# Attention by head pairs, levels of the recurrence between the turnings, key logarithm in the exponents

**Trace summary.** How to read it: one execution, slowest core, us unless ns; L and a number is a source line. 1 busy time by engine, 2 the same in 40 slices (tenths; PEclk the granted TensorE clock), 3 DMA queues, 4 the chain that set the end, 5 groups by cost and what they waited for, 6 DMA issues and landing times.

```text
span 1852.5 us, 17169 instructions
## 1 busy us (share of the span) xinstructions
PE 1459.9 (79%) x6124; PEld 620.3 (33%) x6124; DVE 405.4 (22%) x951; ACT 308.2 (17%) x561; POOL 349.7 (19%) x436
## 2 busy tenths in 40 slices
PE   4999867888488878888887299797588888888883
PEld 1433344545222222222222055554222222222221
DVE  1011377623300000000000312862300000000002
ACT  2002233411011010111110212431111111111111
POOL 2404144000011111111111234410011111111111
PEclk8999976989688898898887699799699899999987
DMA  9788600063399999999995610206399999999991
GB/s 330 256 311 321 250 1 1 2 238 120 118 383 412 416 409 406 407 419 420 417 416 225 240 61 1 91 24 249 159 389 413 408 402 417 415 394 417 418 401 72
DMA packets 96378, 521.06 MB, mean 281 GB/s; under 512 B 15372, under 2 KB 25864, under 8 KB 40272
## 3 DMA queue, kind: packets, MB, share of 16 engines
q1 hardware_dynamic: 80240, 500.19, 67.3%
q0 software_dynamic: 11904, 17.20, 2.7%
q10 hardware_dynamic: 4192, 3.11, 0.6%
HBM read 520.62 MB, written 21.30 MB: 293 GB/s over the span
## 4 chain that ended last, share of the span: by engine, by line
PE 72%; DVE 13%; issue 5%; DMA 5%; ACT 4%; POOL 1%; ACTq 0%; POOLq 0%; SPq 0%; DVEq 0%
PE ps L755 24%; PE ps L767 17%; PE ps L528 5%; PE ps L525 5%; PE ps L718 5%; DMA wt<-in_ada_w 3%; PE ps L748 3%; ACT ar L1027 2%; PE ps L761 2%; PE ps L479 2%; PE ps L582 2%; DVE ar L1507 2%; DVE ar L1504 2%; PE ps L567 1%; DVE wt L1290 1%
## 5 line engine op out<-in xcount | busy, mean ns | idle before, releaser
L755 PE MATMUL ps<-wt,ar 128*64 128x512 f32 x2080 | 464.4, 599 | 2.1 <-ACT ar L1021 2.1
L767 PE MATMUL ps<-wt,ar 128*64 128x512 f32 x1040 | 318.8, 770 | 36.9 <-DVE ar L1507 36.9
L755 PEld LDWEIGHTS ps<-wt,ar 128*64 128x64 f32 x2080 | 153.0, 139 | 302.2 <-issue 300.1
L1503 DVE TENSOR_TENSOR ar<-ar,ps 64x256 f32<-64x256 f32 x65 | 27.5, 423 | 913.7 <-ACT ar L1027 913.7
L767 PEld LDWEIGHTS ps<-wt,ar 128*64 128x64 f32 x1040 | 89.6, 172 | 222.7 <-issue 205.5
L1673 POOL COPY idsc<-ids 128x1 uint32 (+1 forms) x64 | 11.8, 184 | 758.9 <-ACT ar L1024 758.9
L761 PE MATMUL ps<-cf,ar 128*128 128x128 f32 x130 | 35.1, 356 | 145.9 <-DVE ar L1504 145.9
L528 PE MATMUL ps<-ar,wt 128*128 128x512 f32 (+1 forms) x320 | 119.5, 531 | 2.4 <-DVE ar L1128 2.4
L1021 ACT ACTIVATE ar<-ps 128x512 f32<-128x512 f32 x65 | 38.8, 597 | 478.8 <-PE ps L748 478.8
L1024 ACT ACTIVATE ar<-ps 128x512 f32<-128x512 f32 x65 | 38.8, 597 | 458.9 <-PE ps L767 458.9
L525 PE MATMUL ps<-wt,ar 128*128 128x512 f32 x224 | 97.8, 594 | 0.0
(11 more groups left out here) (271 smaller groups left out, 1232.4 us busy)
## 6 DMA issues: line engine op xcount, KB each, us to landing
wt<-in_expert_w_gate SPq DMA_DIRECT2D x65, 2048.0 KB, 9.8
wt<-in_expert_w_up SPq DMA_DIRECT2D x65, 2048.0 KB, 14.4
wt<-in_expert_w_down SPq DMA_DIRECT2D x65, 2048.0 KB, 12.1
wt<-in_ada_w SPq DMA_DIRECT2D x42, 1024.0 KB, 7.1
wt<-in_w_in SPq DMA_DIRECT2D x10, 1024.0 KB, 16.8
wt<-in_w_in SPq DMA_DIRECT2D x4, 2048.0 KB, 16.2
wt<-in_w_out SPq DMA_DIRECT2D x2, 4096.0 KB, 12.9
ar<-in_ada_w SPq DMA_DIRECT2D x6, 1024.0 KB, 16.6
```

The costliest lines, as they stand in the source:

```text
L755: ins = mm(ps[64 * u:64 * u + 64, q, :], hs[:, q, k % 4, 64 * (k // 4):64 * (k // 4) + 64], wt[:, w0 + u * 4096 + k * 512:w0 + u * 4096 + ...
L767: ins = mm(ps[64 * u:64 * u + 64, 4 + q, :], hidT[:, 2 * (j % 2) + j // 2, :], wt[:, w0 + 8192 + j * D + u * 512:w0 + 8192 + j * D + (u + ...
```

**Old kernel.**

| what | value |
|---|---|
| time, median of 3 runs | 1845.19 us (1842.52 to 1848.7) |
| the profiled execution's own time | 1854.37 us |
| its span in the profile | 1852.5 us |
| mean granted TensorE clock | 0.879 |
| busy over the span: PE, DVE, ACT, POOL | 1459.9, 405.4, 308.2, 349.7 us |
| score loop with its tail, first layer / second layer | about 220 to 366 / 1176 to 1244 us |
| start of the output projection, first / second layer | 389.05 / 1256.66 us |
| start of the expert part, first product, second layer | 1322.77 us |

**Computes.**

```python
def windowed_sink_attention(q, k, v, kc, vc, sink):        # 8 heads of 64, 2 kv heads
    s_loc = jnp.where(band, q @ k.T * scale, NEG_INF)      # |q - k| <= 128
    s_ctx = q @ kc.T * scale
    p = softmax(concatenate([s_loc, s_ctx, sink]))
    return p_loc @ v + p_ctx @ vc

def hgrn_forget(z, lb):
    f = lb + (1.0 - lb) * jax.nn.sigmoid(z)
    return jnp.log(f), (1.0 - lb) * jax.nn.sigmoid(-z)     # log_f, k

def gla_chunk_scan(q, k, v, log_f, s0):                    # both directions, 4 heads of 64
    def step(S, inp):
        b = jnp.cumsum(gi, axis=2)
        scores = einsum('bhtd,bhsd,bhtsd->bhts', qi, ki, exp(b_t - b_s))   # s <= t
        o = scores @ vi + (qi * jnp.exp(b)) @ S
        S_new = exp(b_end) * S + (ki * jnp.exp(b_end - b)).T @ vi
```

**Change tried.**

- A round handles a pair of heads of one query tile: 16 rounds in the first layer, 8 in the second. The two score products of a pair go to two neighbouring banks, of a ring of four (0 to 3); one reduction takes both maxima, and one operation each their bias, their sum with the sink, and their inverse. The band mask is added to the 128 columns that it can touch.
- The levels use banks 4 and 5. A round does half a level in the first layer (two of four tiles) and a whole one in the second, on TensorE between the turnings of the two heads of the pair before.
- The key factor k is replaced by its logarithm: ScalarE takes ln k, VectorE subtracts it from the cumulated decay, and GpSimd's differences start from that. VectorE's two products per level, and the two for the decayed keys, are gone.
- The key turnings are done in rounds 1 to 4 and the state updates in rounds 6 and 7, both in bank 7.
- The output projection begins with six of its eight blocks for four banks, while the recurrence's outputs are normed; the last two blocks follow.

The core of the diff, with indents cut; of what is removed only part is shown, as the kernel before stands above:

```diff
-diag = wt[:, DG:DG + 2 * P].rearrange("p (b t) -> p b t", b=2)
+diag = wt[:, DG:DG + 4 * P].rearrange("p (b o t) -> p b o t", b=2, o=2)
-prob = wt[:, PO:PO + 1024].rearrange("p (b t) -> p b t", b=2)
+prob = [[wt[:, o:o + 512] for o in pair] for pair in ((DG + 512, DG + 1024), (DG + 1536, PO))]
...
+def pairs(l):
+    return [(i, t, h) for i, (t, h) in enumerate((t, h) for t in QTL[l] for h in range(0, HEADS, 2))]
+def halves_of(l):
+    return len(QTL[l]) // 2
+def level_of(l, i):
+    return i // halves_of(l), i % halves_of(l)
...
+    every = pairs(l)
+    N = len(every)
+    nq = len(QTL[l])
+    def scores(i, t, h):
         n = T if t >= 2 else CTX
+        if i >= 2:
+            pe.wait_ge(s_e.h, s_e.at(l, 2 * (i - 1)))
+        b = 2 * (i % 2)
+        for odd in range(2):
+            r = 64 * odd
+            ins = mm(ps[:, b + odd, 0:n], qT[r:r + 64, h // 2, t * P:(t + 1) * P], kT[r:r + 64, h // 4, 0:n],
+                     start=True, stop=(t < 2))
         if t >= 2:
-            ins = mm(ps[:, b, CTX:T], cb[:, B_ID:B_ID + P], cb[:, B_BAND + (t - 2) * 256:B_BAND + (t - 1) * 256],
-                     start=False, stop=True)
+            o = P * (3 - t)
+            for odd in range(2):
         ins.then_inc(s_s.h, 1)
-    def attn_transpose(u, t, h):
+    def turn(i, t, h, odd):
+        u = 2 * i + odd
+        pe.wait_ge(s_dg.h, s_dg.at(l, i + 1))
+        if u:
             pe.wait_ge(s_p2v.h, s_p2v.at(l, u))
         for j in range(nk):
-            ins = mm(ps[:, 6, j * P:(j + 1) * P], prob[:, u % 2, j * P:(j + 1) * P], diag[:, u % 2], start=True, stop=True)
+            ins = mm(ps[:, 6, j * P:(j + 1) * P], prob[i % 2][odd][:, j * P:(j + 1) * P], diag[:, i % 2, odd], start=True, stop=True)
         ins.then_inc(s_p2.h, 1)
+    def values(w):
+        pe.wait_ge(s_p2v.h, s_p2v.at(l, HEADS * (w + 1)))
...
+    def level(step, half):
+        if half == 0:
+            pe.wait_ge(s_ele.h, s_ele.at(l, step))
             pe.wait_ge(s_elq.h, s_elq.at(l, step))
+        pe.wait_ge(s_sc.h, s_sc.at(l, copied(l, step, half)))
         buf = (step + 1) % 2
...
+    def keys_T(c):
+        if c:
+            pe.wait_ge(s_kdc.h, s_kdc.at(l, c))
+        else:
+            pe.wait_ge(s_kde.h, s_kde.at(l, 1))
+        for j in range(4):
+            ins = nc.tensor.transpose(ps[:, 7, j * P:(j + 1) * P], sg[:, j // 2, j % 2, c * P:(c + 1) * P], ident)
+        ins.then_inc(s_kdt.h, 1)
         for c in range(NT):
             for h in range(4):
                 r = 64 * (h % 2)
                 o = c * P + (h // 2) * 64
-                ins = mm(ps[r:r + 64, d, o:o + 64], kdt[:, c, 2 * d + h // 2, r:r + 64],
+                ins = mm(ps[r:r + 64, 7, o:o + 64], sg[:, d, h // 2, c * P + r:c * P + r + 64],
                          tok[:, c, 768 + 64 * h:832 + 64 * h], start=True, stop=True)
...
+    for i, t, h in every:
+        scores(i, t, h)
+        if i:
+            turn(*every[i - 1], 0)
+        step, half = level_of(l, i)
+        if step:
+            level(step, half)
+        elif half == 0:
+            own_level(0)
+        if i == halves_of(l) - 1:
+            own_level(1)
+        if i:
+            turn(*every[i - 1], 1)
+        if 1 <= i <= 4:
+            keys_T(i - 1)
+        if i == 6 or i == 7:
+            updates(i - 6)
+        if i >= 5 and i % 4 == 1:
+            values(i // 4 - 1)
+    turn(*every[N - 1], 0)
+    turn(*every[N - 1], 1)
+    pe.wait_ge(s_S.h, s_S.at(l, 2))
     pe.wait_ge(s_qd.h, s_qd.at(l, 1))
-    qd = a_(EL, 2048).rearrange("p (d i t) -> p d i t", d=2, i=2)
+    pe.wait_ge(s_e.h, s_e.at(l, 2 * N))
+    pe.wait_ge(s_sc.h, s_sc.at(l, 4 + 7 * nq))
+    qd = a_(EL + 2048, 2048).rearrange("p (d i t) -> p d i t", d=2, i=2)
...
     ins.then_inc(s_o.h, 1)
+    values(nq - 1)
+    pe.wait_ge(s_wout, 16 * (l + 1))
+    def project(m, ks):
+        t, hf = QTL[l][m // 2], m % 2
+        for k in ks:
+            ins = mm(ps[:, 4 + m % 4, :], mixT[:, k, t * P:(t + 1) * P],
+                     wt[:, WOUT + k * D + hf * 512:WOUT + k * D + (hf + 1) * 512], start=(k == 0), stop=(k == KT - 1))
+        if ks[-1] == KT - 1:
+            ins.then_inc(s_op.h, 1)
+    for m in range(4):
+        if m == 2:
+            pe.wait_ge(s_otc.h, s_otc.at(l, nq))
+        project(m, range(6))
+        if m < 2:
+            pe.wait_ge(s_osq.h, s_osq.at(l, m + 1))
+            mm(ps[:, m, t0:T], cf[:, C_BLK:C_BLK + P], a_(EL + 512 * m, 512)[:, t0:T], start=True, stop=True).then_inc(s_ms.h, 1)
     pe.wait_ge(s_hm.h, s_hm.at(l, 2))
-    pe.wait_ge(s_otc.h, s_otc.at(l, len(QTL[l])))
-    pe.wait_ge(s_plm.h, s_plm.at(l, 2))
-    pe.wait_ge(s_wout, 16 * (l + 1))
+    for m in range(4):
+        project(m, (6, 7))
...
+    for n in range(1, nt):
+        if n >= 2:
+            for m in (2 * n, 2 * n + 1):
                 pe.wait_ge(s_x1.h, s_x1.at(l, m - 3))
...
+                project(m, range(KT))
+        h2_T(n - 1)
...
-            A(sg[:], sg[:], ACT.Ln).then_inc(s_g.h, 1)
+            A(sg[:], sg[:], ACT.Ln)
+            A(kk[:], kk[:], ACT.Ln).then_inc(s_g.h, 1)
...
+    def exponentials(i, t, h):
+        b = i // 4 % 2
+        act.wait_ge(s_mn.h, s_mn.at(l, i + 1))
+        if i >= 2:
+            act.wait_ge(s_p2.h, s_p2.at(l, 2 * (i - 1)))
+        for odd in range(2):
+            A(esk[:, h + odd:h + odd + 1], sink[:, h + odd:h + odd + 1], ACT.Exp, bias=mneg[:, b, h + odd:h + odd + 1])
+            A(prob[i % 2][odd][:, 0:n], ps[:, 2 * (i % 2) + odd, 0:n], ACT.Exp, bias=mneg[:, b, h + odd:h + odd + 1], scale=HD ** -0.5,
+              accum_out=den[:, b, h + odd:h + odd + 1]).then_inc(s_e.h, 1)
...
+    for i, t, h in every:
+        if i:
+            evac_p(*every[i - 1], 0)
+        exponentials(i, t, h)
+        if i:
+            evac_p(*every[i - 1], 1)
+        step, half = level_of(l, i)
+        if half == 0 and step < LEVELS:
...
             A(v, v, ACT.Exp).then_inc(s_ele.h, 1)
+        if i == 0:
+            act.wait_ge(s_kdx.h, s_kdx.at(l, 1))
+            A(sg[:], sg[:], ACT.Exp).then_inc(s_kde.h, 1)
+        if half == 0 and step == LEVELS:
+            act.wait_ge(s_lv.h, s_lv.at(l, 4 + 6 * nq))
+            qd = a_(EL + 2048, 2048).rearrange("p (j t) -> p j t", j=4)
+            A(qd[:, :, t0:T], bb[:].rearrange("p d i t -> p (d i) t")[:, :, t0:T], ACT.Exp).then_inc(s_qde.h, 1)
+    for odd in range(2):
+        evac_p(*every[N - 1], odd)
...
-    V.tensor_scalar(sg[:], sg[:], FMIN, None, ALU.max).then_inc(s_f.h, 1)
+    V.tensor_scalar(sg[:], sg[:], FMIN, None, ALU.max)
+    v.wait_ge(s_pl.h, s_pl.at(l, 1))
+    link(V.tensor_tensor(el[:, 1, 0, :, t0:T], kk[:, 0, :, t0:T], kk[:, 1, :, t0:T], ALU.add))
+    V.tensor_scalar(kk[:], kk[:], FMIN, None, ALU.max).then_inc(s_f.h, 1)
...
+    V.tensor_tensor(kk[:], bb[:], kk[:], ALU.subtract).then_inc(s_b.h, 1)
+    v.wait_ge(s_b.h, s_b.at(l, 2))
+    kc = kk[:].rearrange("p d i (c t) -> p d (i c) t", c=NT)
     for d in range(2):
         e = bc[:, d, :, P - 1] if d == 0 else bc[:, d, :, 0]
-        ins = V.tensor_tensor(sgc[:, d], e.unsqueeze(2).to_broadcast([P, 8, P]), bc[:, d], ALU.subtract)
+        ins = V.tensor_tensor(sgc[:, d], e.unsqueeze(2).to_broadcast([P, 8, P]), kc[:, d], ALU.subtract)
     ins.then_inc(s_kdx.h, 1)
...
+    v.wait_ge(s_ipa.h, s_ipa.at(l, count(l, len(in_groups(l)) - 2, "a")))
+    V.tensor_tensor(el[:, 1, 0, :, t0:T], el[:, 1, 0, :, t0:T], hq[:, :, t0:T], ALU.mult).then_inc(s_elm.h, 1)
...
+    def rowmax(i, t, h):
         n = T if t >= 2 else CTX
+        b = i // 4 % 2
+        v.wait_ge(s_s.h, s_s.at(l, i + 1))
+        link(V.tensor_reduce(mx[:, h:h + 2], ps[:, 2 * (i % 2):2 * (i % 2) + 2, 0:n], AX, ALU.max))
+        V.scalar_tensor_tensor(out=mneg[:, b, h:h + 2], in0=mx[:, h:h + 2], scalar=-HD ** -0.5, in1=nsink[:, h:h + 2],
+                               op0=ALU.mult, op1=ALU.min).then_inc(s_mn.h, 1)
+    def inverse(i, t, h):
+        b = i // 4 % 2
+        v.wait_ge(s_e.h, s_e.at(l, 2 * i + 2))
+        d = den[:, b, h:h + 2]
+        link(V.tensor_tensor(d, d, esk[:, h:h + 2], ALU.add))
+        link(V.reciprocal(d, d))
+        for odd in range(2):
+            ins = V.tensor_scalar(diag[:, i % 2, odd], ident, den[:, b, h + odd:h + odd + 1], None, ALU.mult)
+        ins.then_inc(s_dg.h, 1)
...
-    def operands(step):
...
-        K = halves(el[:, b, 0, :, t0:T])
-        kf, kb = halves(kk[:, 0, :, t0:T]), halves(kk[:, 1, :, t0:T])
-        V.tensor_tensor(K[:, :, :, 0, :], K[:, :, :, 0, :], kf[:, :, :, 0, :], ALU.mult)
-        V.tensor_tensor(K[:, :, :, 1, :], K[:, :, :, 1, :], kb[:, :, :, 1, :], ALU.mult).then_inc(s_elm.h, 1)
...
+    for i, t, h in every:
+        if i:
+            inverse(*every[i - 1])
+        rowmax(i, t, h)
+        if 2 <= i <= 5:
+            evac_keys(i - 2)
+        if i >= 6 and i % 4 == 2:
+            finish((i - 6) // 4)
+        if i == 7 or i == 8:
+            states(i - 7)
+        step, half = level_of(l, i)
+        if step:
```

(157 more changed lines are left out.)

159 lines of the change are left out of this document (33 added, 126 removed).

**Outcome.** The edit saved 3.0% of the run time.

The kernel after takes 1789.45 us (median of 4 runs, 1785.09 to 1792.36) against 1843.86 us for the kernel before; the ratio is 0.9699, with a 95% interval of 0.967 to 0.9729, so about 54 us less. The profiled execution took 1791.14 us, its span is 1789.3 us.

The account below looks back on a forecast made before the run. The two layers' score loops were taken to bound the kernel, as rounds of short steps handed between engines with none full in the first. 44 + 12 - 6 + 7 = 57 us, taken as 48, gave 1797 us, range 1770 to 1826.

Parts of the forecast that it names:

- The first layer's loop: First layer's score loop: from 146 us to 102 us, so 44 us saved.
- hand-overs and a low clock: First layer's loop: time allowed beyond about 78 us of VectorE work, to reach 102 us.
- the stated fifth: First layer's loop: a fifth added for hand-overs between engines, on about 78 us of VectorE work.
- The key products of the levels: First layer's loop: products taken off VectorE, 9.1 + 9.4 = 18.5 us.
- Half the small operations: First layer's loop: 16 rounds by pairs, not 32, save VectorE some 10 us of small operations.
- The second layer's loop: Second layer's score loop: TensorE is busy for 62.27 of 68 us, so only 12 us gained, tail included.
- the tail: Second layer, the stretch behind the score loop: counted together with the loop in the 12 us gain.
- The second layer's head: Second layer's path: a second logarithm of 1.9 us, a 2048-wide subtraction and a maximum cost together 6 us.
- The projection: Out-projection: first layer no longer waits 9.5 us, 7 come back; in the second, the norms give the gain back.
- The strongest way to slower: In-order queues block one another, each of 24 rounds 1 us longer than two old ones: 23 us slower, 1868 us.

Follow-up runs that it names:

- two places: Kernel after, logarithm undone: a level's key products at the end of the round before, 1831.51 us, or behind inverse and row maximum of its own round, 1838.91 us.
- the slower place: Kernel after with the logarithm undone and each level's key products at the end of the round before: 1831.51 us, second layer's loop 85.0 us.

**Why the prediction was right, and where its terms were not.**

The time forecast was 1797 us in a range of 1770 to 1826, faster than before; 1789.45 us was measured. The main cause of the gain is that two things act together: attention in rounds of head pairs, and level operands that no longer pass through VectorE, because the key factor is in the exponent as a logarithm. Neither does it alone. The kernel before with the logarithm alone took 1830.36 us. The kernel after without the logarithm, so with VectorE's key products back, took 1831.51 or 1838.91 us, by the place of these products in VectorE's queue. With both it is 1789.45: parts of 2 to 13 us, and a whole of 54. The prediction added the two up, as if each had a gain of its own.

| loop, us, one profiled execution each | before | logarithm alone | pairs without it, two places | both |
|---|---|---|---|---|
| first layer | 144.3 | 131.5 | 120.6, 128.0 | 101.6 |
| second layer | 75.2 | 67.9 | 85.0, 80.7 | 53.8 |

In the first layer each part has a gain of its own, and the two add up to 29 or 37 of the 42.7 us, by the place. The surplus lies mostly in the second layer, where the pair rounds without the logarithm made the loop 5 to 10 us longer.

**The first layer's loop: 44 us forecast, 42.7 measured, but not made up as forecast.** The forecast was 78 us of VectorE work and 24 for hand-overs and a low clock (of which the stated fifth makes 16). VectorE was busy for 83.8 us and idle for 17.8, and that the two errors cancel is luck. The key products of the levels were read rightly at 18.5 us; the decayed keys' products, 4.5 us more, were not counted. "Half the small operations", put at 10 us, saved nothing: the row maximum, bias, sum, inverse and diagonal took 17.6 + 6.8 + 8.9 + 5.2 + 11.3 = 49.8 us of VectorE before and 15.2 + 11.8 + 6.6 + 2.7 + 14.8 = 51.1 after. The inverse halved as forecast (5.2 to 2.7). The diagonal is as many instructions as before (32), and longer ones; the row maximum is half as many, each over twice the elements. The bias grew by 5.0 us, since joining two heads changed its form: from one input and one value per partition, which never waited (212 to 216 ns, all 32 of them), to two inputs in SBUF, which waits while GpSimd works (160 to 2121 ns; more of this below). The two lines, before and after:

```profile
L1224 DVE TENSOR_SCALAR mneg<-mx,nsink 128x1 f32<-128x1 f32 x32 | 6.8, 214 | 1.1
L1273 DVE SCALAR_TENSOR_TENSOR mneg<-mx,nsink 128x2 f32<-128x2 f32 x16 | 11.8, 737 | 0.6
```

On the other side stand two things that the sum did not have. The score products of a pair run at the same time on the two halves of the array: TensorE was busy with scores for 14.7 us, 33.0 before; with the band product put between them for the latent query tiles, both loops together took 14.2 us more. And the granted clock of the loop was 0.95, 0.79 before, where the forecast reckoned with a low clock; how much of the gain is the clock's was not measured by itself. VectorE's idle time fell from 39.6 to 17.8 us.

**The second layer's loop: 12 us forecast, 21.4 measured** (17.8 without the value products that moved behind it; the forecast's 12 took in the tail, and with it 18.9 were measured). "Has TensorE busy for 62.27 of 68 us, so it gains less" read the limit rightly and drew the wrong end from it. A stretch bound by TensorE gained the more, because the change makes TensorE's own work shorter: scores 10.8 us, 22.7 before, at a clock of 0.91, 0.80 before. Before, the scores and turnings of two heads kept TensorE busy without a gap from 1203.9 to 1211.8 us, at a granted clock of 0.50; after, a round with two heads and a level takes 5.3 us at 1.00. That TensorE's score work is the limit is shown by the run that held the two products of a pair apart: its scores took 21.6 us of TensorE again, and its second loop 62.4 us instead of 53.8.

**The second layer's head: 6 us forecast, 8.0 measured.** Second logarithm 1.81, subtraction 2.30, maximum 1.24, together 5.4 as forecast, and, not counted, the sum and product of the own level (0.61 and 1.24) that stood inside the loop before and stand ahead of it now.

**The projection: 7 us forecast in the first layer, about 5 measured** (84.1 to 79.1 without the value products), **and none in the second,** where the last normed tile came 1.1 us earlier on the same count. The part missing in the first layer stands in the chain: the first tile's norm is reached only when all four banks are nearly done, and TensorE turns that tile before it goes on, so it waits from about 371 to 374.5 us. This was read from the traces; no run undid the projection's order alone.

**The strongest way to slower** was that queues which carry scores, levels and keys in turn block one another. It did not happen in the kernel after, but it is real, by an operation that the forecast did not name: with the key products back on VectorE the second loop took 85.0 or 80.7 us, longer than the 75.2 before the change. At the slower place each round waited for exponential, key product, inverse and turning in a row.

What the ring of four banks brings is small: with one pair of banks in use at a time the kernel took 1795.27 us. What stays open is how the part beyond the sum of the two divides between the shorter chain and the higher clock, as no run held the clock fixed. One round of the second layer gives an idea: without the logarithm it took 11.3 us instead of 5.3, and 2.8 us of this are TensorE's turnings and level products at a granted clock of 0.50 (6.2 us) instead of 1.00 (3.4 us).

**What to carry to other kernels.**

Before adding up the gains of a restructured loop and of an operation taken out of it, ask which chain each sits on: here the kernel with pair rounds gained 2 to 12 of 54 us, at the two places tried, while a level's product still stood in VectorE's in-order queue between an exponential and its matmuls. Two products over 64 rows each belong directly behind one another, on different rows (and here always into different banks; no run put them into one). And small VectorE operations are not cheap by being few, where GpSimd works beside them: count the time that they will wait, and look whether joining two of them gives the new one a second input in SBUF.

**What the hardware showed that was not expected.**

A VectorE operation on 128x2 elements took 0.16 us or 2 us. In the first loop of the kernel after:

```profile
283.76 0.16 DVE L1273 SCALAR_TENSOR_TENSOR mneg<-mx,nsink 128x2 f32<-128x2 f32 x1
...
288.51 2.35 POOL L1690 TENSOR_TENSOR ar<-ar 128x1024 f32<-128x1024 f32 x1 [5.99 <-ACT ar L1015]
288.86 2.01 DVE L1273 SCALAR_TENSOR_TENSOR mneg<-mx,nsink 128x2 f32<-128x2 f32 x1
...
292.75 2.79 DVE L1281 TENSOR_TENSOR den<-den,esk 128x2 f32<-128x2 f32 x1 [0.62 <-ACT wt L988]
293.43 1.07 POOL L1685 TENSOR_TENSOR ar<-ar 128x512 f32<-128x512 f32 x1
294.45 1.06 POOL L1686 TENSOR_TENSOR ar<-ar 128x512 f32<-128x512 f32 x1
```

The bias at 288.86 ends at 290.87, when GpSimd's product (288.51 to 290.86) ends. The sum at 292.75 ends at 295.54 and got in between none of the GpSimd instructions that followed one another until 295.51. The mean over the first loop was 737 ns for the bias (11.8 us in 16), so about 9 us of waiting in this one line. The inverse (L1282), one input of 128x2, took 165 to 167 ns each of its 16 times. With 14 pairs of additions more on GpSimd, 15.0 and 17.3 us of its time in the two loops, VectorE's busy time grew by 5.6 and 6.7 us with the same instructions, and the kernel took 1802.93 us instead of 1789.45. In the first loop the additions stood in time in which GpSimd had waited; in the second they also delayed GpSimd's own products, so there the loss is not VectorE's alone.

The Trainium skill, page "SBUF — State Buffer", section "Who interferes with whom", says that a VectorE instruction with two SBUF inputs contends with a GpSimd instruction that reads SBUF, that the one which issues first gets the shared ports for its whole length, and that a reduction on trn2 never contends. The traces agree: with the additions the second loop's 128x2 sum went from 146 to 588 ns, and the reduction stayed at 1221 and 1216 ns.
